# Norm inputs of a three-stage Strassen transformer block, made product by product instead of k by k

### What is the reference?

```python
def rmsnorm(x, gain):
    y = x * lax.rsqrt(jnp.mean(x * x, axis=-1, keepdims=True) + 1e-5)
    return y * gain

def swiglu_ffn(u, w_in, w_out):
    gate, up = jnp.split(u @ w_in, 2, axis=-1)
    return (jax.nn.silu(gate) * up) @ w_out

h = concat([meta, x])
h = h + 0.5 * swiglu_ffn(rmsnorm(h, ffn1_norm), ffn1_w_in, ffn1_w_out)
u = rmsnorm(h, mix_norm)
q, k, v = split(u @ w_qkv)                  # stick-breaking attention, 8 heads of 128
h = h + attention(q, k, v) @ w_o
h = h + 0.5 * swiglu_ffn(rmsnorm(h, ffn2_norm), ffn2_w_in, ffn2_w_out)
return rmsnorm(h, final_norm)
```

### What was edited?

The inputs of a product are now made whole (all four k) before the next product's, in the order 0, 4, 2, 3, 1, 5, 6, and unit 0 multiplies in that order, k by k as low parts arrive. B11 and B21 are made before the second half's reciprocal. The high part of B11 is split before the last squares (QKV, FFN2). VectorE makes 11 of the 28 low parts instead of 8, GpSimd 17 instead of 20. PSUM banks and regions of the inputs are renamed so that a product's target is free early; unscaled inputs lie in the regions of the inputs, not in scratch. QKV's sums of squares are interleaved with FFN1's last down products. FFN1's first weights are split before the second square root instead of after it. The nine token tiles have nine buffers in the arena, so neither their loads nor the first weights' load wait.

```diff
-UNIT_BANKS = ({"a": 0, "b": 6, "c": 2, "d": 4}, {"a": 0, "b": 6, "c": 2, "d": 4}, {"a": 1, "b": 2, "c": 3, "d": 5})
-INPUT_OF = (0, 6, 1, 2, 4, 5, 3)
-MADE = (1, 3, 5, 6, 7, 8, 8)
-MAKES = 8
-BY_DVE = (3, 6)
-BY_POOL = (0, 1, 2, 4, 5)
+UNIT_BANKS = ({"a": 0, "b": 6, "c": 2, "d": 4}, {"a": 4, "b": 0, "c": 6, "d": 2}, {"a": 1, "b": 2, "c": 3, "d": 5})
+NORM_BANKS = ((6, 4), (0, 2), (2, 4))
+MADE = (0, 4, 2, 3, 1, 5, 6)
+REGION_OF = (range(7), (2, 4, 1, 5, 3, 6, 0), range(7))
+STEPS_TO = {"B11": 0, "B21": 4, "B12": 8, "T1": 12, "B22": 16, "T3": 20, "T2": 24, "T4": 28}
+PART_OF = ("B11", "T2", "T1", "T3", "B21", "T4", "B22")
+ROWS = {"B11": (0, 0), "B21": (HK, 0), "B12": (0, 1), "B22": (HK, 1)}
+LO_BY_DVE = ((0, 1), (0, 3), (4, 1), (4, 3), (2, 3), (3, 3), (1, 3), (5, 1), (5, 3), (6, 1), (6, 3))
+LO_BY_POOL = tuple((v, k) for v in MADE for k in range(HK) if (v, k) not in LO_BY_DVE)
...
+def over(u, v):
+    return PRODUCTS * u + (MADE.index(v) if isinstance(u, int) and u == 0 else v) + 1
...
+        def plain(name, at, cols):
+            with nc.sbuf_tensor(name + "_at", [P, at], F32), nc.sbuf_tensor(name, [P, cols], F32) as there:
+                return there
+        plain_x = plain("plain_x", 6 * 1024, (META_TILE + 1) * D_MODEL)
+        plain_regions = {j: plain(f"plain{j}", 6 * 1024 + (PRODUCTS - 1 - j) * 4160, 4160) for j in (0, 3, 5, 6)}
...
-                if t >= 4:
-                    sp_eng.wait_ge(x_transposed, t - 3)
-                sp_eng.dma_start(x_tiles[0:rows, t % 4, :], src).then_inc(x_loaded[t % 4], 16)
+                sp_eng.dma_start(x_tiles[0:rows, t, :], src).then_inc(x_loaded[t], 16)
...
-            sp_eng.wait_ge(x_transposed, META_TILE + 1)
             load_weights(0, 0)
             ffn(FFN1)
...
+                weight_lo(3, 6)
...
-                for p in range(HK):
-                    for e in BY_POOL:
-                        m = PRODUCTS * p + e
-                        v = inputs(n, INPUT_OF.index(e))
-                        pool.wait_ge(norms[n]["hi"], m + 1)
-                        nc.gpsimd.tensor_tensor(flat(n, v[:, 1, p]), part(n, p, e), flat(n, v[:, 0, p].bitcast(F32)),
-                                                ALU.subtract).then_inc(norms[n]["lo_pool"], 1)
-                with pool.Fori(0, UNITS[n] - 1) as u:
+                for v, k in LO_BY_POOL:
+                    ins = inputs(n, v)
+                    pool.wait_ge(norms[n]["hi"], hi_count(v, k))
+                    nc.gpsimd.tensor_tensor(flat(n, ins[:, 1, k]), part(n, PART_OF[v], k),
+                                            flat(n, ins[:, 0, k].bitcast(F32)), ALU.subtract)\
+                        .then_inc(norms[n]["lo_pool"], 1)
+                for at, v in enumerate((0, 6, 1, 2, 4, 5)):
+                    weight_lo(v, 7 + at)
+                with pool.Fori(1, UNITS[n] - 1) as u:
...
+            def split_rows(n, v):
+                for k in range(HK):
+                    act.wait_ge(norms[n]["un"], STEPS_TO[PART_OF[v]] + k + 1)
+                    if v == 0 and n == FFN2:
+                        act.wait_ge(o_grouped, INPUT_FREE)
+                    if v == 6:
+                        lo_made(act, n, 1, k)
+                    nc.scalar.activation(flat(n, inputs(n, v)[:, 0, k]), part(n, PART_OF[v], k), ACT.Copy)\
+                        .then_inc(norms[n]["hi"], 1)
...
+                        if n != FFN1 and c == 1 and at == KT - 2:
+                            split_rows(n, 0)
                         tile_ready(c, kt)
                         square(c, kt, KT * c + at)
+                    if n == FFN1 and c == 1:
+                        meanwhile()
                     root(c)
                 if n == FFN1:
-                    meanwhile()
-                for p in range(HK):
-                    for e in range(PRODUCTS):
-                        m = PRODUCTS * p + e
-                        v = inputs(n, INPUT_OF.index(e))
-                        act.wait_ge(s["un"], MAKES * p + MADE[e])
-                        nc.scalar.activation(flat(n, v[:, 0, p]), part(n, p, e), ACT.Copy).then_inc(s["hi"], 1)
+                    split_rows(n, 0)
...
+                def first_unit():
+                    split_rows(n, 4)
+                    copy_x(0)
+                    split_rows(n, 2)
+                    first_out(0)
+                    for v in (3, 1, 5, 6):
+                        split_rows(n, v)
+                    act.wait_ge(s["w_loaded"], 64)
+                    weight_hi(n, 0)
+                    act.wait_ge(s["mixed"], 4)
+                    product_over(0, 3)
+                    weight_hi(n, 6)
+                    act.wait_ge(s["mixed"], 7)
+                    for v in (1, 2, 4, 5):
+                        product_over(0, v)
+                        weight_hi(n, v)
+                    if ffn:
+                        silu_second(0)
...
-                dve.wait_ge(s["rstd"], 2)
...
+            def rows(n, name):
+                (kt, c), half = ROWS[name], HALF[n]
+                dve.wait_ge(norms[n]["rstd"], c + 1)
+                for k in range(HK):
+                    nc.vector.scalar_tensor_tensor(out=part(n, name, k),
+                                                   in0=flat(n, h[:, kt + k, c * half:(c + 1) * half]),
+                                                   scalar=gains[:, n, kt + k:kt + k + 1],
+                                                   in1=banks(n, NORM_BANKS[n][c]),
+                                                   op0=ALU.mult, op1=ALU.mult).then_inc(norms[n]["un"], 1)
+            def combine(n, name, in0, in1, over_split=None):
+                for k in range(HK):
+                    dve.wait_ge(norms[n]["un"], max(STEPS_TO[in0], STEPS_TO[in1]) + k + 1)
+                    if over_split is not None:
+                        lo_made(dve, n, over_split, k)
+                    nc.vector.tensor_tensor(part(n, name, k), part(n, in0, k), part(n, in1, k), ALU.subtract)\
+                        .then_inc(norms[n]["un"], 1)
+            def rows_lo(n, v, ks):
+                for k in ks:
+                    ins = inputs(n, v)
+                    dve.wait_ge(norms[n]["hi"], hi_count(v, k))
+                    nc.vector.tensor_tensor(flat(n, ins[:, 1, k]), part(n, PART_OF[v], k),
+                                            flat(n, ins[:, 0, k].bitcast(F32)), ALU.subtract)\
+                        .then_inc(norms[n]["lo"], 1)
+            def combinations(n):
+                rows(n, "B12")
+                if n != FFN2:
+                    rows_lo(n, 0, (1, 3))
+                combine(n, "T1", "B12", "B11")
+                rows_lo(n, 4, (1, 3))
+                rows(n, "B22")
+                rows_lo(n, 2, (3,))
+                combine(n, "T3", "B22", "B12")
+                combine(n, "T2", "B22", "T1", over_split=2)
+                rows_lo(n, 3, (3,))
+                combine(n, "T4", "B21", "T2", over_split=4)
+                rows_lo(n, 1, (3,))
+                rows_lo(n, 5, (1, 3))
+                rows_lo(n, 6, (1, 3))
...
+                        if n == FFN1 and c == 3 and dt == HK:
+                            rows(QKV, "B11")
...
-            dve.wait_ge(h_high, META_TILE + 1)
             reciprocal(FFN1, 0)
+            rows(FFN1, "B11")
+            rows(FFN1, "B21")
             reciprocal(FFN1, 1)
-            norm_halves(FFN1)
+            combinations(FFN1)
             units(FFN1)
             down(FFN1, ALL_CHUNKS)
+            rows(QKV, "B21")
             reciprocal(QKV, 1)
-            norm_halves(QKV)
+            combinations(QKV)
...
+                if n == KT + 5:
+                    rows(FFN2, "B11")
+                if n == 2 * KT - 1:
+                    rows_lo(FFN2, 0, (1, 3))
                 add_output(n)
+            rows(FFN2, "B21")
             reciprocal(FFN2, 1)
-            norm_halves(FFN2)
+            combinations(FFN2)
...
-                def unit(u, first):
-                    if first and n != FFN2:
-                        pe.wait_ge(s["w_lo"], 2)
-                        inputs_made(pe, n, PRODUCTS * HK)
-                        for v in range(2):
-                            multiply(v, range(HK))
-                    elif first:
-                        pe.wait_ge(s["w_lo"], 2)
-                        for kt in range(HK):
-                            inputs_made(pe, n, PRODUCTS * kt + PRODUCTS)
-                            multiply(0, [kt])
-                            multiply(1, [kt])
-                        inputs_made(pe, n, PRODUCTS * HK)
-                    else:
-                        pe.wait_ge(s["w_lo"], PRODUCTS * u)
-                        pe.wait_ge(s["silu0"], u)
-                        multiply(0, range(HK))
-                        pe.wait_ge(s["w_lo"], PRODUCTS * u + 2)
-                        pe.wait_ge(s["y"], u)
-                        multiply(1, range(HK))
+                def first_unit():
+                    if n == QKV:
```

(130 more changed lines are left out.)

### Where does the old version spend its time?

How to read it: one execution, slowest core, us unless ns; L and a number is a source line. 1 busy time by engine, 2 the same in 40 slices (tenths; PEclk the granted TensorE clock), 3 DMA queues, 4 the chain that set the end, 5 groups by cost and what they waited for, 6 DMA issues and landing times.

```text
span 2126.2 us, 35378 instructions
## 1 busy us (share of the span) xinstructions
PE 1965.9 (92%) x12808; PEld 1786.1 (84%) x12808; DVE 1097.4 (52%) x1584; ACT 686.4 (32%) x1226; POOL 1004.0 (47%) x671
## 2 busy tenths in 40 slices
PE   4699999999999985999979999959999999899997
PEld 4699999999999975999978887747777777788886
DVE  5455455554555555334368880174444444454445
ACT  5322222222111124222279882142222222221212
POOL 4554454454534416445467763164454544543340
PEclk8899999999999997999999999979999999999999
DMA  3122222223322200332322212002222222233221
GB/s 120 31 65 84 89 65 84 82 72 125 120 80 83 96 20 21 109 109 95 105 81 67 82 52 60 20 5 84 74 79 84 70 83 84 84 134 109 79 89 79
DMA packets 164783, 167.64 MB, mean 79 GB/s; under 512 B 7920, under 2 KB 130800, under 8 KB 164736
## 3 DMA queue, kind: packets, MB, share of 16 engines
q1 hardware_dynamic: 164736, 166.99, 24.6%
HBM read 126.74 MB, written 40.22 MB: 79 GB/s over the span
## 4 chain that ended last, share of the span: by engine, by line
PE 44%; issue 28%; POOL 19%; ACT 5%; DVE 2%; DMA 1%; POOLq 0%; ACTq 0%; SPq 0%; DVEq 0%
PE psum L1173 14%; PE psum L1174 14%; PE psum L1175 14%; POOL arena L514 13%; POOL arena L522 4%; PE psum L1200 2%; ACT scratch L825 1%; ACT arena L790 1%; DVE scratch L1100 1%; ACT psum L827 1%; DVE psum L896 0%; DMA scratch<-w_out_dram 0%; ACT scratch L875 0%; PE psum L1187 0%; PE psum L1323 0%
## 5 line engine op out<-in xcount | busy, mean ns | idle before, releaser
L1173 PE MATMUL psum<-arena 128*128 128x260 f32 (+4 forms) x4008 | 1280.0, 319 | 126.1 <-POOL arena L522 92.3
L1175 PE MATMUL psum<-arena 128*128 128x260 f32 (+4 forms) x4008 | 1262.8, 315 | 0.0
L1174 PE MATMUL psum<-arena 128*128 128x260 f32 (+4 forms) x4008 | 1261.2, 315 | 0.0
L1173 PEld LDWEIGHTS psum<-arena 128*128 128x128 f32 x4008 | 759.5, 189 | 194.2 <-issue 99.3
L1175 PEld LDWEIGHTS psum<-arena 128*128 128x128 f32 x4008 | 758.8, 189 | 47.4
L1174 PEld LDWEIGHTS psum<-arena 128*128 128x128 f32 x4008 | 758.9, 189 | 45.8 <-issue 3.1
L514 POOL TENSOR_TENSOR arena<-scratch,arena 128x512 fp32r<-128x512 f32 x371 | 512.7, 1404 | 563.4 <-ACT arena L655 563.4
L655 ACT ACTIVATE arena<-scratch 128x512 fp32r<-128x512 f32 x392 | 224.1, 622 | 509.3 <-DMA scratch<-w_in_dram 261.5
L956 DVE SCALAR_TENSOR_TENSOR h<-psum,h 128x260 f32<-128x260 f32 (+1 forms) x528 | 272.1, 516 | 224.2 <-PE psum L1175 224.1
L968 DVE TENSOR_TENSOR scratch<-scratch,psum 128x520 f32<-128x520 f32 (+1 forms) x280 | 193.0, 689 | 375.2 <-PE psum L1175 360.9
L971 DVE TENSOR_TENSOR scratch<-scratch 128x512 f32<-128x512 f32 x212 | 252.1, 1189 | 215.7 <-POOL arena L514 193.2
(11 more groups left out here) (72 smaller groups left out, 1002.1 us busy)
## 6 DMA issues: line engine op xcount, KB each, us to landing
scratch<-w_in_dram SPq DMA_DIRECT2D x88, 512.0 KB, 4.8
scratch<-w_out_dram SPq DMA_DIRECT2D x22, 1024.0 KB, 4.9
qkv<-scratch SPq DMA_DIRECT2D x48, 260.0 KB, 2.1
scratch<-w_qkv_dram SPq DMA_DIRECT2D x24, 512.0 KB, 4.5
scratch<-qkv SPq DMA_DIRECT2D x24, 512.0 KB, 3.8
hidden<-scratch SPq DMA_DIRECT2D x44, 260.0 KB, 2.1
scratch<-hidden SPq DMA_DIRECT2D x11, 1040.0 KB, 5.0
hidden<-scratch SPq DMA_DIRECT2D x44, 256.0 KB, 2.1
```

The lines of the kernel that those rows point to most:

```text
L1173: nc.tensor.matmul(dst, wh, xh, start=start, stop=False, skip_group_check=True)
L1174: nc.tensor.matmul(dst, wh, xl, start=False, stop=False, skip_group_check=True)
L1175: return nc.tensor.matmul(dst, wl, xh, start=False, stop=stop, skip_group_check=True)
```

### How fast was the old version?

| | before |
|---|---|
| median of 3 runs | 2130.8 us |
| profiled execution, its own time | 2127.97 us |
| span of the profile | 2126.2 us |
| TensorE matmul busy | 1965.9 us (92%) |
| VectorE busy | 1097.4 us (52%) |
| GpSimd busy | 1004.0 us (47%) |
| ScalarE busy | 686.4 us (32%) |
| granted TensorE clock, mean | 0.972 |

### What was predicted before the run?

The prediction took TensorE to bound the kernel, waiting for the norm where the change acts. Gains of 20.5 (FFN1), 19.5 (QKV) and 14 us (FFN2) sum to 54, less 4 for low clock: 2081 us, range 2069 to 2096.

### Faster or slower?

Change in run time: -0.30%.

The change took the kernel from 2130.68 us to 2123.99 us (medians of 8 runs each): ratio 0.9970, 95% interval 0.9961 to 0.9979. That is 6.7 us faster, against 50 us forecast; the profiled execution took 2123.26 us, with a span of 2121.3 us.

The account below looks back on a forecast made before the run.

Parts of the forecast that it names:

- TensorE stood still before unit 0, and product-wise inputs let it start beneath the norm: TensorE waits 36.0 us before FFN1's unit 0 and 32.7 us before QKV's; whole inputs per product let it run beneath the norm.
- VectorE has 16 rows or combinations left at 0.7 us and 11 low parts at 0.7 us, 20 to 23 us: VectorE's work left from the second reciprocal (794.3 in QKV), forecast at about 20 to 23 us.
- GpSimd's low parts take 1.34 us each: In QKV's norm, GpSimd has 17 low parts left after the change, forecast at 23 us.
- The last inputs come 28 us after the reciprocal: In QKV, the last product's inputs were forecast at 822.6, about 28 us after the reciprocal, and its end at 825.5.
- Gains of 20.5, 19.5 and 14 us in FFN1, QKV and FFN2: Forecast time saved by unit 0 ending earlier in each stage, 54 us in sum; FFN2 already had two products under the norm.
- 4 us off for a low clock: Deducted from the 54 us because the sparse stretch's clock was 0.68 and the last products may run at it.
- Slower if in-order waits tie the engines up: first_unit's waits on ScalarE and VectorE, low clock (5.2 us a product) and late units 1 give 2140 us; slower 0.02.
- Tokens' loads are worth little: Less waiting for tokens was forecast to bring little, because transposes are fed already.

### Why was the prediction wrong?

**The main cause.** About 50 us were forecast and 6.7 us came, because the change moved operands of VectorE in the norms from PSUM to SBUF: before it 12 of a norm's 16 differences and VectorE's 8 low parts read one input from PSUM, after it none does. VectorE's instructions with two SBUF inputs and GpSimd's subtractions hold each other up: in QKV's norm VectorE's differences took 1330 ns and its low parts 1513 ns in place of about 690. With one input of each such VectorE instruction of the changed kernel read from PSUM instead, and the order untouched, the kernel took 2084.32 us against 2127.03 us before the change on the same chip: 42.7 us gained. With the operands left in SBUF but GpSimd's low parts given to VectorE, it took 2107.84 us there. And the old kernel, its PSUM operands replaced by SBUF ones, went up to 2165.18 us.

The Trainium skill states this on the page "SBUF — State Buffer", section "SBUF: two separate sides": the two engines share a port pair that is locked for a whole instruction, when VectorE has two SBUF inputs and GpSimd reads SBUF, and whoever comes second is blocked. The traces agree: 0.69 us goes to 1.33 to 1.51 us on VectorE and GpSimd's 1.30 us to 1.58 us, in QKV's norm. In FFN1 one low part of GpSimd even waited through many of VectorE's instructions, and took 9.54 us.

**Step by step.**

- *TensorE stood still before unit 0, and product-wise inputs let it start beneath the norm.* Right. It started at 43.29 instead of 69.82 in FFN1.
- *VectorE has 16 rows or combinations left at 0.7 us and 11 low parts at 0.7 us, 20 to 23 us.* This is the step that failed. The count was short as well: 8 scaled rows and 16 differences are left, 24 and not 16. That the total wasn't short is luck: 27 instructions at 0.7 are 18.9 us and not 20 to 23, and the 35 real ones took 22.3 us in the kernel with a PSUM input each, at 0.64 apiece. The weight lies in the price. The 0.7 us was read from scaled rows with a PSUM input and from a single difference of two SBUF tiles, which began at 795.81, just before GpSimd's first low part (795.86), and took the undisturbed 0.70 us; for the new ones, with two SBUF inputs, QKV's norm shows 1330 ns (12 differences) and 1513 ns (9 low parts). Against 690 ns that is 7.7 + 7.4 = 15.1 us more on VectorE in that norm alone. The trace before had a warning: the first difference of FFN1's norm, two SBUF inputs beside GpSimd, took 1.60 us where those with a PSUM input took 0.70. It was a faint one, as the next three of its kind took 0.77 to 0.83 us: each stood alone between instructions with a PSUM input. In unbroken runs they are far dearer.
- *GpSimd's low parts take 1.34 us each.* Also too low: 1577 ns in QKV, and 1832 ns over 30 of those in FFN1 and QKV, one of them the 9.54 us above.
- *The last inputs come 28 us after the reciprocal.* VectorE's low parts ended at 829.4, 37 us after it (792.2), and the sums that products 5 and 6 wait for stood behind them in the queue. TensorE waited 7.16 us there, and 6.89 us in the same place of FFN2. With a PSUM input VectorE's low parts ended 22.3 us after the reciprocal (780.1 to 802.4).
- *Gains of 20.5, 19.5 and 14 us in FFN1, QKV and FFN2.* By ScalarE's first copy of unit 1 (96.05, 848.66, 1436.98 before; 92.62, 842.09, 1431.72 after) they were 3.4 and 3.1 us, and FFN2 lost 1.3 us. In the kernel with a PSUM input for each of VectorE's differences and low parts (78.17, 816.55, 1393.44) they were 17.9, 14.2 and 11.4 us, 43.5 in all: making the inputs product by product gains as argued, and each term was 2.6 to 5.3 us too high even without the conflict.
- *4 us off for a low clock.* TensorE's granted clock over QKV's norm and unit 0 was 0.75 after the change (61 us from 788) and 0.72 before it. It was a consequence: with a PSUM input for VectorE, and nothing done about the clock, it was 0.92 over the 61 us from the same point of the work.
- *Slower if in-order waits tie the engines up.* They do hold TensorE in QKV (7.16 us), because five low parts ahead of the sums take 8.56 us. With a PSUM input for VectorE the order is the same and the wait is 1.76 us, so it wasn't the independent danger that it was taken for.
- *Tokens' loads are worth little.* No run isolated them. The first root of FFN1 came at 22.86, against 22.14 before, so they brought nothing there; the first weights were mixed from 19.12 instead of 31.62, which can be part of FFN1's 3.4 us.

### What carries over to other kernels?

When work on VectorE is reordered beside a busy GpSimd, price each instruction by where its inputs lie: a row with a PSUM operand says nothing of the same instruction with two SBUF inputs, and neither does one that met no GpSimd instruction or stood alone. If both engines must work, keep one input of VectorE's two in PSUM where banks are free; if not, giving all of it to VectorE can be the faster choice, as its 28 low parts at 0.69 us beat 11 plus 17 that wait for each other. Here the buffers that left PSUM to make banks free took back most of what the reordering gave.

### What did the runs show of the hardware?

- Which engine pays varies. Late in FFN1's norm VectorE ran eight differences in 4.96 us and went on without a gap, while one low part of GpSimd took 9.54 us and ended 1.1 us after VectorE's run; the next two took 1.25 us each. In QKV they alternated, about 1.7 us for one of each. What decides between the two stays open.
- A VectorE instruction with two SBUF inputs that stood alone between others with a PSUM input cost VectorE little: four in QKV's norm before the change took 769 ns on average, while GpSimd's low parts beside them took 1.73 to 1.79 us in place of 1.27.
- The output doesn't matter: a difference of two SBUF tiles written to PSUM took 1621 ns beside GpSimd; in the kernel before, the same difference with one input in PSUM took 696 ns.
- The three-operand row (h, a gain for each partition, a PSUM bank) stayed at 748 ns beside GpSimd, although it reads SBUF for two of them.
- TensorE's granted clock followed the supply of inputs: 0.75 with the conflict (busy for 40.15 of 61 us) and 0.92 without it (50.48 of 61 us), over the same work.
